# Opening of a backbone layer on eight cores: tiles of tokens taken by fours, own tokens first, prompt tokens inside the first head

### What is the reference?

```python
mod = silu(cond) @ w_mod + b_mod
shift, scale, gate = split(mod, 3)          # cond differs for prompt and sample
h = layernorm(x) * (1 + scale) + shift
qa, ka, va, za, qr, kr, vr, zr = split(h @ w_in)
# sample tokens: q and k get a rotary embedding, cached keys and values are added
w = softmax(q1 @ k1.T / 8) - lam * softmax(q2 @ k2.T / 8)      # 8 heads, 64 per half
oa = rmsnorm(w @ v) * subln_g * (1 - lam_init)
oa = (oa * silu(za)) @ w_pa
orr = (layernorm(ret_fwd(qr, kr, vr) + ret_bwd(qr, kr, vr)) * gn_g * silu(zr)) @ w_pr
g = sigmoid(h @ w_gate + b_gate)
m = ga * oa + gr * orr
y = layernorm(alpha * x + gate * (m @ w_out)) * ln_g + ln_b
```

### Which lines change?

The tiles are taken by fours, in the order own, own, other, other, prompt. A block of `hT` is now 512 columns of one `kt`, written by one instruction of ScalarE or VectorE by a table. The root is computed for two tiles at once. The load of a tile from the ninth on waits for the whole of an earlier group to be transposed, and those from the fifth on wait for the fourth load of `w_mod`. Ten projection units instead of seven stand in the opening (`z` 1, `qr` 2 and `v` 3 are new there). The opening has no work on the prompt tiles but the issue of their loads: their statistics, roots and norms stand in steps 1 to 19 of the attention as fixed by three tables (keys are steps, values tiles or pairs for `STATS_AT`, `ROOT_AT` and `NORM_AT`), and their transposes are 8 new units `x` of the first head with two parts each (two f32 transposes a part), read by VectorE. In every head the 256 cached keys are taken in step 8 of a group's nine instead of step 0. The load of the second head's weights is issued behind the last own root. Lines left out are marked "...".

```diff
@@ -191,11 +195,9 @@
 
 
     st = Arena(nc, at_E, p2.cur)
-    t.XT = [st.alloc(f"XT{i}", [128, D]) for i in range(3)]
     sx = Arena(nc, at_QD, at_QD + 12 * KB)
-    t.XT += [sx.alloc(f"XT{i}", [128, D]) for i in range(3, 6)]
     sg = Arena(nc, at_gate, at_gate + 8 * KB)
-    t.XT += [sg.alloc(f"XT{i}", [128, D]) for i in range(6, 8)]
+    t.XT = [(sg if i in (3, 7) else st if i > 3 else sx).alloc(f"XT{i}", [128, D]) for i in range(NX)]
...
-ACT_BLOCKS, DVE_BLOCKS = (0, 1, 2, 3, 4, 5), (6, 7)
-
...
+BLOCK_ENGINE = ("ADADADAD", "AADAAADA", "AADAAADA", "AADAADAD")
+START_UNITS = (("kr", 1), ("qr", 1), ("v", 1), ("z", 1), ("kr", 2), ("v", 2), ("qr", 2), ("kr", 3), ("v", 3), ("kr", 4))
+
+
+def block_count(e, q, kt):
+
+    return sum(BLOCK_ENGINE[x][y] == e for x in range(len(BLOCK_ENGINE)) for y in range(8) if 8 * x + y <= 8 * q + kt)
+
+
+def wait_block(eng, s, q, kt):
+
+    if BLOCK_ENGINE[q][kt] == "A":
+        eng.wait_ge(s.hT_a, block_count("A", q, kt))
+    else:
+        eng.wait_ge(s.hT_d, block_count("D", q, kt))
+
+
+def wait_quad(eng, s, q):
+
+    eng.wait_ge(s.hT_a, block_count("A", q, 7))
+    eng.wait_ge(s.hT_d, block_count("D", q, 7))
 
 
 def sp_start(nc, d, t, s):
...
@@ -404,19 +412,18 @@
     sp.dma_start(out=t.condT, in_=d.condT).then_inc(s.cond_ld, 16)
     sp.dma_start(out=t.ident, in_=d.ident).then_inc(s.id_ld, 16)
     for g in range(20):
-        if g == 2:
-            sp.wait_ge(s.wm_ld0, 16)
         if g == 4:
-            sp.wait_ge(s.wm_ld2, 16)
+            sp.wait_ge(s.wm_ld3, 16)
             sp.dma_start(out=t.ropeC[:, 0:1024], in_=d.ropeC[:, 0:1024]).then_inc(s.rope_ld0, 16)
             sp.dma_start(out=t.ropeS[:, 0:1024], in_=d.ropeS[:, 0:1024]).then_inc(s.rope_ld0, 16)
         if g == 12:
             sp.dma_start(out=t.ropeC[:, 1024:2048], in_=d.ropeC[:, 1024:2048]).then_inc(s.rope_ld1, 16)
             sp.dma_start(out=t.ropeS[:, 1024:2048], in_=d.ropeS[:, 1024:2048]).then_inc(s.rope_ld1, 16)
         if g >= NX:
-            sp.wait_ge(s.x_tr, 4 * ((g - NX) // 2 + 1))
-        sp.dma_start(out=t.XT[g % NX], in_=d.xs[g * 128:(g + 1) * 128, :]).then_inc(ld[g % NX], 16)
-    sp.wait_ge(s.x_tr, 40)
+            sp.wait_ge(s.x_tr, 8 * (g // 4 - 1))
+        row = QUADS[g // 4] * 512 + g % 4 * 128
+        sp.dma_start(out=t.XT[g % NX], in_=d.xs[row:row + 128, :]).then_inc(ld[g % NX], 16)
+    sp.wait_ge(s.u_pe, U2[0, "x", 7] + 1)
     sp.dma_start(out=t.gate_bc, in_=d.bgrow).then_inc(s.row_ld, 16)
 
 
...
-            pool.wait_ge(s.xn, g - NX + 1)
-        pool.tensor_tensor(out=t.rsl[u], in0=t.mv[u][:, 1:2], in1=t.epsm, op=ALU.add).then_inc(s.ln_rs, 1)
-        pool.wait_ge(s.ln_rs, 4 * g + 1)
-        pool.tensor_tensor(out=t.rsl[u], in0=t.rsl[u], in1=t.mhalf2[:, 0:1], op=ALU.pow).then_inc(s.ln_rs, 1)
-        pool.wait_ge(s.ln_rs, 4 * g + 2)
-        pool.tensor_tensor(out=t.nbl[u], in0=t.mv[u][:, 0:1], in1=t.rsl[u], op=ALU.mult).then_inc(s.ln_rs, 1)
-        pool.wait_ge(s.ln_rs, 4 * g + 3)
-        pool.tensor_tensor(out=t.nbl[u], in0=t.zero1, in1=t.nbl[u], op=ALU.subtract).then_inc(s.ln_rs, 1)
-
-    for g in range(4):
-        root(g)
+    root(nc, t, s, 0)
+    root(nc, t, s, 1)
+    root(nc, t, s, 2)
+    rope(nc, t, s, 0, "kr", 1)
+    root(nc, t, s, 3)
+    rope(nc, t, s, 0, "qr", 1)
+    root(nc, t, s, 4)
+    root(nc, t, s, 5)
+    rope(nc, t, s, 0, "kr", 2)
+    root(nc, t, s, 6)
+    rope(nc, t, s, 0, "qr", 2)
+    root(nc, t, s, 7)
     pool.dma_start(out=t.ckT, in_=d.ckT.rearrange("h p j -> p h j")).then_inc(s.ck_ld, 16)
     for j in range(2):
         pool.dma_start(out=t.cvb[:, j, :, 0:128],
                        in_=d.cv[j * 128:(j + 1) * 128, :].rearrange("p (h v) -> p h v", h=8)).then_inc(s.cv_ld, 16)
-    for p in range(10):
-        for g in (2 * p + 4, 2 * p + 5):
-            if g < 20:
-                root(g)
-        if p == 5:
-            load_wa(nc, d, t, s, 1)
-        for kind, a in units_behind(p):
-            if kind in ("qr", "kr"):
-                rope(nc, t, s, 0, kind, a)
+    load_wa(nc, d, t, s, 1)
+    rope(nc, t, s, 0, "kr", 3)
+    rope(nc, t, s, 0, "kr", 4)
+
+
+def root(nc, t, s, p):
+
+    pool = nc.gpsimd
+    u = p % (NX // 2)
+    pool.wait_ge(s.ln_stat, 6 * p + 6)
+    if p >= NX // 2:
+        pool.wait_ge(s.xn, 2 * p + 2 - NX)
+    pool.tensor_tensor(out=t.rsl2[u], in0=t.var2[u], in1=t.epsm, op=ALU.add).then_inc(s.ln_rs, 1)
+    pool.wait_ge(s.ln_rs, 4 * p + 1)
+    pool.tensor_tensor(out=t.rsl2[u], in0=t.rsl2[u], in1=t.mhalf2, op=ALU.pow).then_inc(s.ln_rs, 1)
+    pool.wait_ge(s.ln_rs, 4 * p + 2)
+    pool.tensor_tensor(out=t.nbl2[u], in0=t.mean2[u], in1=t.rsl2[u], op=ALU.mult).then_inc(s.ln_rs, 1)
+    pool.wait_ge(s.ln_rs, 4 * p + 3)
+    pool.tensor_tensor(out=t.nbl2[u], in0=t.zero2, in1=t.nbl2[u], op=ALU.subtract).then_inc(s.ln_rs, 1)
 
 
 def load_gate(nc, d, t, s, hf):
...
-        act.wait_ge(s.ln_rs, 4 * g + 4)
-        act.activation(out=t.XT[u], in_=t.XT[u], func=AF.Identity, scale=t.rsl[u], bias=t.nbl[u]).then_inc(s.xn, 1)
-
     for g in range(4):
-        norm(g)
...
+    silu_tanh(nc, t, s, 0, 1)
+    act_blocks(nc, t, s, 1)
+    for q in (2, 3):
+        for g in range(4 * q, 4 * q + 4):
+            norm(nc, t, s, g)
+        act_blocks(nc, t, s, q)
     act.wait_ge(s.lam, 2)
     act.activation(out=t.lsum, in_=t.lsum, func=AF.Exp).then_inc(s.lam_exp, 1)
 
 
+def norm(nc, t, s, g):
+
+    u = g % NX
+    nc.scalar.wait_ge(s.ln_rs, 4 * (g // 2) + 4)
+    nc.scalar.activation(out=t.XT[u], in_=t.XT[u], func=AF.Identity, scale=t.rsl[u], bias=t.nbl[u]).then_inc(s.xn, 1)
+
...
 def pe_start(nc, d, t, s):
     pe = nc.tensor
 
...
+    def block(q, kt, pair):
+
+        n = 8 * q + kt
+        if n >= 6 and pair == 0:
+            wait_block(pe, s, (n - 6) // 8, (n - 6) % 8)
+        for i in (2 * pair, 2 * pair + 1):
+            ins = pe.transpose(t.PS[:, n % 6, i * 128:(i + 1) * 128], t.XT[(4 * q + i) % NX][:, kt * 128:(kt + 1) * 128], t.ident)
+        if pair:
+            ins.then_inc(s.x_tr, 1)
+
+    def blocks(q):
+        for pair in range(2):
+            pe.wait_ge(s.xn, 4 * q + 2 * pair + 2)
+            for kt in range(6):
+                block(q, kt, pair)
+
+    def rest(q):
+        for kt in (6, 7):
+            block(q, kt, 0)
+            block(q, kt, 1)
+
+    def unit(kind, a):
+        wait_quad(pe, s, QUADS.index(a))
+        for x in range(PARTS):
+            unit_part(nc, t, s, 0, kind, a, x)
 
     pe.wait_ge(s.id_ld, 16)
-    for k in range(4):
-        turn(0, k)
+    blocks(0)
     pe.wait_ge(s.sil, 3)
     for j in range(16):
...
     ins.then_inc(s.mod_mm, 1)
-    for k in (2, 3):
-        turn(1, k)
-    for p in range(2, 10):
-        for k in range(4):
-            turn(p, k)
-        for kind, a in units_behind(p):
-            pe.wait_ge(s.hT_a, len(ACT_BLOCKS) * 2 * (a + 1))
-            pe.wait_ge(s.hT_d, len(DVE_BLOCKS) * 2 * (a + 1))
-            for x in range(PARTS):
-                unit_part(nc, t, s, 0, kind, a, x)
+    rest(0)
+    for kind, a in START_UNITS[0:4]:
+        unit(kind, a)
+    blocks(1)
+    rest(1)
+    for kind, a in START_UNITS[4:6]:
+        unit(kind, a)
+    blocks(2)
+    rest(2)
+    for kind, a in START_UNITS[6:7]:
+        unit(kind, a)
+    blocks(3)
+    rest(3)
+    for kind, a in START_UNITS[7:10]:
+        unit(kind, a)
 
...
+    dve_blocks(nc, t, s, 0)
+    stats(nc, t, s, 4)
+    stats(nc, t, s, 5)
+    unit_read(nc, t, s, 0, "kr", 1)
+    stats(nc, t, s, 6)
+    stats(nc, t, s, 7)
+    unit_read(nc, t, s, 0, "qr", 1)
+    unit_read(nc, t, s, 0, "v", 1)
+    stats(nc, t, s, 8)
+    unit_read(nc, t, s, 0, "z", 1)
+    dve_blocks(nc, t, s, 1)
+    stats(nc, t, s, 9)
+    unit_read(nc, t, s, 0, "kr", 2)
+    stats(nc, t, s, 10)
+    stats(nc, t, s, 11)
+    unit_read(nc, t, s, 0, "v", 2)
+    dve_blocks(nc, t, s, 2)
+    stats(nc, t, s, 12)
+    stats(nc, t, s, 13)
+    unit_read(nc, t, s, 0, "qr", 2)
+    stats(nc, t, s, 14)
+    stats(nc, t, s, 15)
+    dve_blocks(nc, t, s, 3)
+    for kind, a in START_UNITS[7:10]:
+        unit_read(nc, t, s, 0, kind, a)
     dve.wait_ge(s.lam_exp, 1)
     dve.tensor_tensor(out=t.neglam, in0=t.lsum[:, 1:2], in1=t.lsum[:, 0:1], op=ALU.subtract).then_inc(s.lam, 1)
     dve.wait_ge(s.lam, 5)
...
-FIRST_UNITS = ((), (("kr", 1), ("qr", 1), ("v", 1)), (("kr", 2), ("v", 2)), (("kr", 3),), (("kr", 4),))
-HEAD_UNITS = AHEAD_UNITS + OWN_UNITS
+FIRST_OWN = (("z", 2), ("v", 4)) + tuple(("x", kt) for kt in range(8)) + (("k", 0), ("q", 0), ("v", 0), ("z", 0))
 Z_ORDER = {1: 0, 2: 1, 0: 2}
 GROUPS = (2, 3, 4, 5, 0, 1)
 GROUP_STEPS = (9, 9, 9, 9, 1, 1)
 STEPS = sum(GROUP_STEPS)
 ON_DELAY, TR_DELAY = 2, 3
+STATS_AT = {1: 16, 2: 17, 3: 18, 4: 19}
+ROOT_AT = {2: 8, 4: 9}
+NORM_AT = {2: 16, 3: 17, 5: 18, 7: 19}
...
     for h in range(8):
-        todo = [("own", h) + x for x in own]
+        todo = [("own", h) + x for x in (own if h else first)]
         todo += [("ahead", h + 1) + x for x in ahead] if h < 7 else gates
```

(111 more changed lines are left out.)

19 lines of the change are left out of this document (7 added, 12 removed).

### Where does the old version spend its time?

One profiled execution on the slowest core, in us unless ns is written; L12 is line 12 of the kernel. 1 busy time (PEld: TensorE's weight loads), 2 busy tenths in 40 slices (PEclk: granted clock), 3 DMA queues, 4 the chain that ended last, 5 costly groups with the idle time before them and its releaser, 6 DMA issues.

```text
span 1084.6 us, 26708 instructions; the slowest of 8 cores (1079.0 to 1084.6 us)
## 1 busy us (share of the span) xinstructions
PE 959.1 (88%) x9360; PEld 641.6 (59%) x9360; DVE 572.6 (53%) x1497; ACT 549.8 (51%) x830; POOL 362.7 (33%) x519
## 2 busy tenths in 40 slices
PE   1266998999989999998999799999999899999995
PEld 1255656666666666666666487778877543444462
DVE  1376457455564645556464535555555521224788
ACT  1187584856656566665657446665566521121110
POOL 2246224142332515233352112222222277623332
PEclk9988899999999999999999999999999999999998
DMA  9996030020301102030243102222255046789963
GB/s 164 216 281 123 34 59 2 21 41 2 60 2 37 26 21 41 2 60 3 41 60 52 28 2 35 35 36 36 36 74 123 6 81 114 100 179 147 182 183 143
DMA packets 58176, 78.25 MB, mean 72 GB/s; under 512 B 5568, under 2 KB 48320, under 8 KB 57792
## 3 DMA queue, kind: packets, MB, share of 16 engines
q0 software_dynamic: 42640, 38.80, 26.0%
q1 hardware_dynamic: 13536, 37.30, 10.3%
q10 hardware_dynamic: 1872, 0.44, 0.3%
HBM read 103.80 MB, written 11.53 MB: 106 GB/s over the span
## 4 chain that ended last, share of the span: by engine, by line
PE 67%; DVE 11%; issue 8%; DMA 7%; ACT 5%; POOL 1%; DVEq 0%; SPq 0%; ACTq 0%; POOLq 0%
PE PS L1533 14%; PE PS L855 12%; PE PS L1236 10%; PE PS L789 10%; PE PS L834 6%; PE PS L786 4%; DMA s_wm<-w_mod 3%; PE PS L1579 3%; DMA s_XT<-xs 3%; PE PS L1241 3%; DVE s_on L1078 2%; DMA s_WG<-wg 1%; DVE s_rs L1019 1%; ACT s_onr L1348 1%; DVE s_oa L1049 1%
## 5 line engine op out<-in xcount | busy, mean ns | idle before, releaser
L908 ACT ACTIVATE s_E<-PS 128x1024 bf16<-128x1024 f32 x304 | 298.5, 1020 | 179.0 <-PE PS L834 170.1
L855 PE MATMUL PS<-s_vS,s_E 128*128 128x129 bf16 x2176 | 171.1, 221 | 3.8 <-DVE s_oa L1049 3.8
L855 PEld LDWEIGHTS PS<-s_vS,s_E 128*128 128x128 bf16 x2176 | 133.9, 98 | 56.8 <-issue 36.6
L789 PE MATMUL PS<-s_hTa,s_WA 128*128 128x512 bf16 x576 | 154.4, 381 | 0.5 <-ACT s_hTa L512 0.5
L1131 POOL TENSOR_TENSOR s_ss<-s_ss,s_eps 128x2 f32<-128x2 f32 x48 | 9.4, 196 | 261.7 <-DVE s_o L1053 261.7
L1533 PE MATMUL PS<-s_hTa,s_WG 128*128 128x512 bf16 (+1 forms) x416 | 90.7, 373 | 3.5 <-DMA s_WG<-wg 2.1
L834 PE MATMUL PS<-s_qT,s_kT 64*128 64x256 bf16 x1088 | 88.1, 273 | 3.5 <-ACT s_E L908 3.5
L1236 PE MATMUL PS<-s_WR,s_hTa 128*128 128x256 bf16 x768 | 89.9, 273 | 0.0
L1545 ACT ACTIVATE s_ta<-PS,s_bgTh 128x512 f32<-128x512 f32 (+1 forms) x26 | 17.0, 654 | 140.1 <-PE PS L1533 136.0
L1236 PEld LDWEIGHTS PS<-s_WR,s_hTa 128*128 128x128 bf16 x768 | 73.8, 98 | 7.8
L1101 POOL TENSOR_TENSOR s_rs<-s_rs,s_ropeS 128x512 f32<-128x512 f32 x48 | 60.7, 1265 | 36.3 <-DVE s_rs L1019 36.0
(11 more groups left out here) (182 smaller groups left out, 1741.0 us busy)
## 6 DMA issues: line engine op xcount, KB each, us to landing
s_WG<-wg POOLq DMA_DIRECT2D x16, 1024.0 KB, 11.3
s_XT<-xs SPq DMA_DIRECT2D x20, 512.0 KB, 13.1
s_WA<-wa POOLq DMA_DIRECT2D x8, 1024.0 KB, 11.1
s_WR<-wr POOLq DMA_DIRECT2D x8, 768.0 KB, 9.3
s_X<-xs SPq DMA_DIRECT2D x12, 512.0 KB, 6.9
y<-s_Z SPq DMA_DIRECT2D x11, 512.0 KB, 5.1
s_wm<-w_mod POOLq DMA_DIRECT2D x5, 1024.0 KB, 27.5
s_Z<-w_out SPq DMA_DIRECT2D x8, 512.0 KB, 5.9
```

Source lines behind the costliest of these rows:

```text
L789: ins = pe.matmul(PS[:, b, :], lhsT=W[:, x, c0:c0 + 128], rhs=hcols(t, x, a * 512, 512), start=(x == 0), stop=(x == 7))
L855: ins = pe.matmul(PS[:, 4 + qt, m * 256:m * 256 + 129], lhsT=E[:, m, j, qt * 128:(qt + 1) * 128], rhs=vap, start=(kp == 0 and j == 0 and m ...
L908: act.activation(out=t.E[gs % 3], in_=PS[:, b:b + 2, :].rearrange("p m (j q) -> p m j q", j=2), func=AF.Exp, scale=0.125).then_inc(s.ex, 1)
```

### How long did it take before?

| what | value |
|---|---|
| median of 3 runs | 1086.84 us (1086.12 to 1122.65) |
| profiled execution, its own time | 1085.62 us |
| span of the profiled core (slowest of 8) | 1084.6 us |
| spans of the 8 cores | 1079.0 to 1084.6 us |
| TensorE busy | 959.1 us (88% of the span), 9360 matmuls |
| VectorE, ScalarE, GpSimd busy | 572.6, 549.8, 362.7 us |
| loads of token tiles (`s_XT<-xs`) | 20 of 512 KB |
| loads of the modulation's weights for the opening | 4 of 1024 KB |
| loads of a head's attention weights | 8 of 1024 KB |

### What was expected?

Loads were taken to bound the kernel up to the first scores, TensorE behind the opening. 12 us from the opening plus 2 in the first head, minus 4 for stalls and cached keys, gave 10 us: 1076.5 us, range 1068 to 1085.

### Faster or slower?

The kernel now needs 2.5% more time.

The changed kernel takes 1111.48 us (median of 4 runs, 1109.0 to 1120.8) against 1086.67 us of the kernel before: a ratio of 1.0246, 95% interval 1.0168 to 1.0323. It is slower beyond doubt, but whether by more than 2% these runs leave open. The forecast was 1076.5 us. Every ratio here, and in the experiments every time beside it, leaves out executions in which the cores of one die ran some per cent longer at a lower clock, and a ratio is not the quotient of two medians.

A forecast was written before the change was run, and what follows sets the result against it.

The forecast's parts named there:

- The loads: Opening: fourth w_mod load at about 42 us, then about 9 MB in 35 us, last needed tile near 80 us.
- Bound by its loads up to the first scores: Opening, up to 110.58 us: loads, not TensorE, set the time; waiting for 16 tiles instead of 20 gives 12 us.
- From the last tile to the first scores: End of opening: about 8 us from statistics to block writes, then three units, 6 to 11 us; first scores near 98 us.
- Stalls in the first head: First head: norms between exponentials and TensorE reaching the first prompt transpose before the last norm cost 3 us.
- The clock: End of opening: three units take 1.9 us each at full clock, 3.6 us at the lower one.
- Three units out, 32 transposes in: First head: three units leave (5.7 us), 32 f32 transposes enter (3.8 us), so 2 us less.
- The cached keys last: All heads: later need of cached keys moves the need of v units a step forward, perhaps 1 us in all.
- The rival: DMA engines idle between groups, opening ends no earlier, prompt work stalls first head 6 us: 1092 us; no separate chance given.

### Why was the prediction wrong?

**The main cause.** Most of the 25 us come from one thing: the preparation of the four prompt tiles (statistics, root, norm) was put into steps 1 to 7 of the first head at places where its inputs were not yet ready, in front of exponentials whose inputs were. The first 19 steps hold 16.7 us of the slowdown and the opening 3.1. ScalarE works through its program in order, so the norm of the first prompt tile, at step 2, held the fourth exponential back from 114.7 to 120.7 us, and TensorE stood 5.04 us for it. From the first to the twentieth exponential the changed kernel needs 48.8 us, the one before 32.1. With that preparation alone left out the stretch took 35.2 us and the kernel 1095.3 instead of 1111.5 us. With the whole work kept but its places moved a few steps back, and the transposes set behind two more projection units, it took 38.2 us and the kernel 1098.4 and 1100.3 us. So, by the differences between these runs, 10.6 of the 16.7 us are the place, 3 are the work of preparing, and 3.1 are left with the prompt transposes and their block writes. The Trainium skill, page "PSUM — Partial Sum Buffer", section "Engine vs sequencer instructions", says that the queues of ScalarE, VectorE and GpSimdE are strict FIFO. By that rule, the trace agrees: a ready exponential waited 6.0 us behind a norm that was not.

**Step by step.**

- *The loads: right.* The prediction had the fourth `w_mod` load at 42 us and the last needed tile at 80 us, with a gap or two; on core 0 they came at 42.2 and 79 us, with one gap from 66.8 to 71.6 us.
- *"Bound by its loads up to the first scores": this step failed, for the kernel before already.* There, on core 2, the chain of waits leaves the tile loads at 76.9 us, and the last tile had landed 22 us before the first scores at 110.58 us. What stood behind it was work in the engines' order. With the change the last needed tile landed at 79 us on core 0 instead of by 87, and the first scores came 3 us later (111.2 against 108.1 us).
- *From the last tile to the first scores: this step failed.* It was put at 8 us for statistics, root, norm, transposes and block writes, plus 6 to 11 us for three units, so first scores near 98 us. They came at 111.2 us on core 0, 32 us behind the last tile instead of 18. The units took 5.4 us; the rest, put at 8 us, took 26.8. The sum counted the chain of one tile, as if the engines had nothing ahead of it. In fact the statistics of a landed tile stood in VectorE's program behind the third group's block writes and began only at 89.2 us, 10 us late, and then a group of four tiles had to pass. Its 32 transposes took 7.2 us, at a granted clock of 0.51 (96.5 to 106 us), where 16 had taken 1.92 us in the kernel before. With only VectorE's order changed, and no load, the first exponential moved from 112.9 to 105.8 us. With one root of GpSimd moved ahead of a rotary besides, and the prompt work spaced, it came at 102.2 us (99.9 on the earliest core).
- *Stalls in the first head: this step failed most.* They were put at 3 us, on the argument that ScalarE takes four norms of 1.25 us between exponentials and that TensorE comes to the first prompt transpose before the last norm is done. A norm's own 1.24 us was right; its wait for statistics and root was not counted, nor were TensorE's waits for block writes. TensorE waited 4.6 us for the last norm alone, 6.6 for exponentials and 5.1 for block writes, 16.3 us in all against 3.9 before.
- *The clock was in the sum only for the three units.* In the stalled steps TensorE's granted clock was 0.85 and 0.76 in two windows of 12 and 13 us, and eight products took 1.05 us instead of 0.63. With the preparation left out it was 0.90 to 0.95 over the first 19 steps (before: 0.92 to 1.00). The same 315 matmuls were then busy for 27.4 us (core 4) or 28.8 us (core 0) instead of 32.5, so the clock made 4 to 5 of the 13.6 us and idle time about 9.
- *Three units out, 32 transposes in: not seen in the total.* Even with the preparation left out the first 19 steps took 3.1 us more than before. TensorE waited 5.4 us there for block writes, 4.0 of them for one that stood behind VectorE's computation of the decay and its reading of the first outputs. The steps from the 20th to the 39th exponential fell by 0.8 us.
- *The cached keys last: about right.* It was put at 1 us; taking them first again in heads 2 to 8 gave 0.9 us back, 0.8 of it in heads 3 to 8.

**The rival.** The prediction's way to the other side was that the opening ends no earlier and the prompt work costs 6 us, 1092 us in all. Its direction is what happened: the opening ended 3.1 us later. Its reason, idle DMA engines between groups, did occur: they moved 26 GB/s from 66.8 to 71.6 us, ahead of the fourth group's loads, and nothing from 79 to 86 us. But the second gap stood behind the last tile that the first scores needed, and the first one cost nothing here, since the fourth group's statistics began 10 us after its tiles had landed. And its 6 us are what the well-placed prompt work costs (38.2 - 32.1 = 6.1 us); as placed, it was 16.7.

**Does the idea pay when repaired?** Not as far as it was tried. With the statistics earlier, the prompt work spaced and the last root ahead of the rotary, the cores that kept their clock ended at a median of 1083.6 us against 1080.7 before: the attention starts 7.6 us earlier, but its first 19 steps cost 6.1 us more, and heads 2 to 8 another 4.3. The kernel's ratio was 1.0041 (1.0002 to 1.0080).

### What carries over to other kernels?

When work is moved into another stage, look at each engine's program around the new place and ask what stands there behind it and whether its inputs are ready; the instruction's own time is the small part of its price. Before loads are made fewer to start a stage earlier, look whether the chain of waits stands on them to its end: here, in the kernel before, it left them 34 us before the first scores. The path behind the last transfer has to be added up for the whole group that must pass and in program order, not for one tile. To find such a fault in a profile, look for an engine that is idle while its next but one instruction has all its inputs.
